# A decoder block on eight cores: the first stage ordered per engine, its norm factor spread by TensorE, and the two ends of the attention stage moved

**Profiler page.** The page is one execution under the profiler, slowest core; times in us unless marked ns, Lnnn a source line. Parts: engine busy times, 40 slices in busy tenths (PEclk is TensorE's granted clock), DMA queues, the critical chain, the costliest instruction groups (busy, mean ns, idle before and its releaser), DMA issues.

```text
span 1353.3 us, 24887 instructions; the slowest of 8 cores (1344.3 to 1353.3 us)
## 1 busy us (share of the span) xinstructions
PE 1300.2 (96%) x9112; PEld 716.8 (53%) x9112; DVE 669.2 (49%) x772; ACT 536.5 (40%) x867; POOL 374.8 (28%) x427
## 2 busy tenths in 40 slices
PE   2969999999999999999999999999999999999997
PEld 1535556766766766766444444544444444444443
DVE  4758993266666666678634446832212432122123
ACT  4724533366676577576421123621112321111111
POOL 3737870055165165151000002611101210000000
PEclk9989999999999999999999999999999999999999
DMA  9576732233144133286351105348744113444111
GB/s 237 179 154 190 191 98 70 54 91 76 41 103 94 41 91 82 48 161 196 78 94 16 20 12 140 141 76 152 134 78 76 47 63 65 77 77 79 27 52 62
DMA packets 65558, 127.38 MB, mean 94 GB/s; under 512 B 5648, under 2 KB 40480, under 8 KB 65312
## 3 DMA queue, kind: packets, MB, share of 16 engines
q0 software_dynamic: 21344, 51.91, 23.4%
q1 hardware_dynamic: 42656, 68.65, 15.6%
q10 hardware_dynamic: 1440, 5.24, 1.3%
HBM read 155.06 MB, written 22.63 MB: 131 GB/s over the span
## 4 chain that ended last, share of the span: by engine, by line
PE 91%; DMA 3%; DVE 2%; issue 2%; ACT 1%; SPq 1%; POOL 0%; DVEq 0%; ACTq 0%; POOLq 0%
PE ps L320 69%; PE ps L1719 11%; PE ps L1405 4%; PE ps L1138 3%; DMA xin<-x_own 2%; PE ps L1113 2%; DMA u<-u_d 1%; PE ps L1708 1%; SPq L443 1%; PE ps L557 1%; PE ps L1601 1%; DVE xsp L760 0%; DVE wcv L744 0%; DMA u_d<-uT 0%; DVE uT L779 0%
## 5 line engine op out<-in xcount | busy, mean ns | idle before, releaser
L320 PE MATMUL ps<-h2T,wf 128*128 128x512 bf16 x1408 | 304.2, 379 | 0.0
L320 PEld LDWEIGHTS ps<-h2T,wf 128*128 128x128 bf16 x1408 | 137.6, 98 | 166.3
L320 PE MATMUL ps<-hT_own,wq 128*128 128x512 bf16 x768 | 176.9, 382 | 3.6 <-DVE qT L1265 2.0
L1772 DVE TENSOR_TENSOR aT<-sgf,ps 128x512 bf16<-128x512 f32 x88 | 60.5, 687 | 237.1 <-PE ps L320 237.1
L1736 ACT ACTIVATE sgf<-ps 128x512 f32<-128x512 f32 x88 | 52.5, 597 | 245.0 <-PE ps L320 245.0
L1719 PE MATMUL ps<-wf,aT 128*128 128x512 bf16 x660 | 144.1, 379 | 0.0
L1306 DVE SCALAR_TENSOR_TENSOR tmp<-ps,bias 128x1024 f32<-128x1024 f32 x96 | 113.0, 1219 | 52.5 <-PE ps L1113 51.8
L320 PE MATMUL ps<-hT_own,wglu 128*128 128x512 bf16 (+1 forms) x640 | 119.6, 341 | 3.0 <-DVE uT L779 2.6
L320 PEld LDWEIGHTS ps<-hT_own,wq 128*128 128x128 bf16 x768 | 71.9, 98 | 86.1 <-issue 8.4
L320 PE MATMUL ps<-hT_own,hT_halo 128*128 128x512 bf16 x512 | 116.3, 380 | 0.0
L320 PE MATMUL ps<-wq,hT_own 128*128 128x128 bf16 x1536 | 105.5, 222 | 0.0
(11 more groups left out here) (151 smaller groups left out, 1789.4 us busy)
## 6 DMA issues: line engine op xcount, KB each, us to landing
wf<-w_f POOLq DMA_DIRECT2D x55, 512.0 KB, 6.3
wq<-w_qkv POOLq DMA_DIRECT2D x12, 768.0 KB, 7.9
xin<-x_own SPq DMA_DIRECT2D x16, 512.0 KB, 11.8
x<-x_own SPq DMA_DIRECT2D x16, 512.0 KB, 17.4
y<-x SPq DMA_DIRECT2D x15, 512.0 KB, 2.6
bias<-bias SPq DMA_DIRECT2D x12, 512.0 KB, 6.4
xin<-x_halo ACTq DMA_DIRECT2D x10, 512.0 KB, 5.7
u_d<-uT SPq DMA_DIRECT2D x8, 520.0 KB, 4.8
```

Of the source, the lines that this page charges most:

```text
L320: ins = e.matmul(out, l, r, start=(start and i == 0), stop=(stop and i == len(pairs) - 1))
L1772: e.tensor_tensor(out=self.aT[:, j, qq * 512:(qq + 1) * 512], in0=self.sgf[n % 2][:, :], in1=self.bank[self.p6_pair(n) + 1][:, :], op=ALU. ...
```

**Timings so far.**

| | before |
|---|---|
| median of 3 runs | 1356.75 us (1355.21 to 1357.28) |
| profiled execution, slowest core | span 1353.3 us |
| PE busy | 1300.2 us (96%) |
| DVE busy | 669.2 us (49%) |
| ACT busy | 536.5 us (40%) |
| POOL busy | 374.8 us (28%) |

**Task.**

```python
def rms_norm(x, g):
    xf = x.astype(jnp.float32)
    y = xf * lax.rsqrt(jnp.mean(xf * xf, axis=-1, keepdims=True) + RMS_EPS)
    return (y * g.astype(jnp.float32)).astype(x.dtype)

# x (1, 16384, 1024) f32, DEPTH 1
h = rms_norm(x, g_pre_mix[l])
z = h @ w_in[l]
q, k, v, glu_in, z_ga, z_gc = jnp.split(z, ...)
y_attn = dilated_attention_mixer(q, k, v, rel_bias_table, w_attn_out[l])   # 3 groups x 8 heads of 64, dilations 1, 4, 16
# conv mixer: u * sigmoid(gate), causal depthwise conv of 31 taps, layer norm, silu, 1024 x 1024 product
y_conv = conformer_conv_mixer(glu_in, b_glu[l], w_dw[l], b_dw[l], g_conv_ln[l], b_conv_ln[l], w_conv_out[l], b_conv_out[l])
merged = jax.nn.sigmoid(z_ga) * y_attn + jax.nn.sigmoid(z_gc) * y_conv
x = x + rms_norm(merged @ w_mix_out[l], g_post_mix[l])
h = rms_norm(x, g_pre_ffn[l])
x = x + rms_norm(swiglu_ffn(h, w_ffn_in[l], w_ffn_out[l]), g_post_ffn[l])  # hidden 2816
```

**Change tried.**

- The norm's factor is read as one row of 1024 values (`grow`), multiplied on TensorE by a row of ones and copied from PSUM to `gbc1` by VectorE; before, a full 128 x 1024 tile was read from DRAM.
- PE, ACT and DVE each have their own order of the first stage's steps: `t` a transpose, `s` a square or scale, `e` an evacuation, `g` a GLU product (`a` and `b` its two parts). The product of block 0 over tokens 0 to 511 comes after four transposes instead of six.
- The GLU weights have a fourth buffer, over the space of `wq`; weights 0, 1 and 2 are read after the powers 0, 1 and 7 instead of 1, 3 and 5; halo tiles 23 and 24 are read after the GLU products of block 2.
- The statistics of the convolution norm move from the end of the first stage to after the first group of attention.
- Gates 0 to 2 are evacuated by ScalarE as exp(-z), all of them; GpSimd adds 1 and takes the power -1. The mix products of gate 0 are issued by VectorE ahead of the last products of the attention norm. The first square after the mix waits for `mT` 30.

```diff
 def evac_on_dve(n):
-    return n % 3 == 2
+    return n % 3 == 2 and n < STEP0[NU]
...
+        self.wg += [over(self.nc, "wglu3", [128, 2, 1024], BF16, self.o_wq + 6144)]
+        self.wg_slot = [0, 1, 2, 3, 0, 1, 2, 0]
...
+    def own_order(self, engine):
+        text = {
+            "PE": "t0 t1 t2 t3 g00 t4 t5 g10 t6 t7 g01 t8 t9 a11 t10 t11 b11 g02 t12 t13 a12 t14 t15 b12 g03 t16 g13 g0h g1h",
+            "ACT": "s0 s1 s2 e0 s3 e2 s4 s5 g00 e4 s6 s7 g10 e6 s8 s9 s10 s11 g01 e8 e10 s12 s13 g11 s14 s15 g02 e12 "
+                   "e14 g12 s16 g03 e16 g13 g0h g1h s17 s18 s19",
+            "DVE": "s0 s1 s2 e1 s3 e3 s4 s5 g00 e5 s6 s7 g10 e7 s8 s9 s10 s11 g01 e9 e11 s12 s13 g11 s14 s15 g02 e13 "
+                   "e15 g12 s16 g03 g13 g0h g1h s17 s18",
+        }[engine]
...
         self.pA_load(e, 0)
-        e.dma_start(out=self.gbc1[:, :], in_=self.gbc_d[:, 3, :]).then_inc(*tk.dma("gbc1", 0))
-        for n in range(1, 6):
+        e.dma_start(out=self.grow[:, :], in_=self.gbc_d[0:1, 3, :]).then_inc(*tk.dma("gbc1", 0))
+        for n in range(1, 4):
             self.pA_load(e, n)
...
+        e.wait_ge(*tk.at("sq", 1))
+        for n in range(4, 6):
+            self.pA_load(e, n)
...
-            if n in (1, 3, 5):
-                load_wg(n // 2)
+            if n in (0, 1, 7):
+                load_wg(min(n, 2))
...
+        e.wait_ge(*tk.at("gone"))
+        e.wait_ge(*tk.at("gbc1"))
+        for half in range(2):
+            ins = e.matmul(self.bank[half][:, :], self.gone[:, :], self.grow[:, half * 512:(half + 1) * 512],
+                           start=True, stop=True)
+        ins.then_inc(*tk.inc("gps"))
...
+        e.wait_ge(*tk.at("gps"))
+        e.tensor_copy(out=self.gbc1[:, :], in_=self.pst[0][:, :]).then_inc(*tk.number("gbs", (), "vset", 1))
...
-                    if n + 5 < 32:
+                    if n + 5 < 32 and not (c == 2 and n > 17):
                         self.pA_load(e, n + 5)
                     square(n + 3)
                     evac(n)
+            if c == 2:
+                self.pA_load(e, 23)
+                self.pA_load(e, 24)
...
+        e.wait_ge(*tk.at("minus"))
+        for it in range(NPRE - 1):
+            for which in range(2):
+                raw = self.gate_raw(it, which)
+                e.wait_ge(*tk.at(*evac_key(STEP0[NU] + 2 * it + which)))
+                e.tensor_scalar(out=raw, in0=raw, scalar1=1.0, scalar2=None, op0=ALU.add
+                                ).then_inc(*tk.number("gate1", (it, which), "vones", 1))
+                e.wait_ge(*tk.at("gate1", it, which))
+                e.tensor_tensor(out=raw, in0=raw, in1=self.stat[:, 3, 61:62].broadcast_to([128, 512]),
+                                op=ALU.pow).then_inc(*tk.number(("sga", "sgc")[which], (it,), "vones", 1))
...
-            e.activation(out=dst, in_=src, func=AF.Identity).then_inc(*tk.inc("pja", i))
+            if u == NU:
+                e.activation(out=dst, in_=src, func=AF.Exp, scale=-1.0).then_inc(*tk.inc("pja", i))
+            else:
+                e.activation(out=dst, in_=src, func=AF.Identity).then_inc(*tk.inc("pja", i))
...
             half = len(work) // 2
             for u, k in work[:half]:
                 self.p2_evac_vector(e, u, k)
+            if G == 0:
+                self.conv_stats(e)
...
         for gi in GROUPS[NG - 1]:
             evac_pv(gi)
+        self.mix_products(e, 0)
         for hp, k in NORM_AT.get(NG, ()):
             self.norm_product(e, hp, k)
```

More of the change, by code:

```diff
@@ L343, in pA_tiles @@
         self.gbc1 = A.alloc("gbc1", [128, 1024], F32)
+        self.grow = over(self.nc, "grow", [1, 1024], F32, self.o_wq)
+        self.gone = over(self.nc, "gone", [1, 128], F32, self.o_wq + 4096)
         self.wtap = [A.alloc("wtap%d" % i, [128, NPH * NM * NPH], F32) for i in range(2)]
@@ L358, in pA_tiles @@
         self.halo_step = {(2 + i * nstep // 15 // 4, i * nstep // 15 % 4): 17 + i for i in range(15)}
[L360 to L372, removed]
+    def own_order(self, engine):
+        text = {
[5 rows of a table added]
+        }[engine]
+        out = []
+        for word in text.split():
+            if word[0] in "gab":
+                out.append((word[0], int(word[1]), -1 if word[2] == "h" else int(word[2])))
+            else:
+                out.append((word[0], int(word[1:])))
+        return out
     def tail_order(self):
@@ L487, in load_wg @@
         def load_wg(c):
-            if c >= 3:
-                e.wait_ge(*tk.at("glu", c - 3, -1))
-            e.dma_start(out=self.wg[c % 3][:, :, :], in_=self.w_glu[c]).then_inc(*tk.dma("wg", c % 3, c))
+            if c >= 4:
+                e.wait_ge(*tk.at("glu", max(k for k in range(c) if self.wg_slot[k] == self.wg_slot[c]), -1))
+            e.dma_start(out=self.wg[self.wg_slot[c]][:, :, :], in_=self.w_glu[c]
+                        ).then_inc(*tk.dma("wg", self.wg_slot[c], c))
         def add(c, q):
@@ L521, in pA_gpsimd @@
         for c in range(2, KC + 2):
-            if c + 2 < KC:
-                load_wg(c + 2)
+            if 3 <= c < KC - 1:
+                load_wg(c + 1)
             if c in (5, 6):
                 u = c - 5
+                e.wait_ge(*tk.at("glu", 3, -1))
                 e.dma_start(out=self.wq[u][:, :, :], in_=self.w_qkv[weight_row(u)]).then_inc(*tk.dma("wq", u, u))
@@ L559, in transposes, with glu @@
             ins.then_inc(*tk.inc("tr", n))
[L561 to L571, removed]
+        def glu(c, tt, parts=(0, 1)):
+            if 0 in parts:
+                if tt == 0:
+                    e.wait_ge(*tk.at("wg", c))
+                if (c, tt) == (0, 0):
+                    e.wait_ge(*tk.at("gbs"))
+                if (c, tt) in self.slot_of and self.slot_of[(c, tt)] >= 2:
+                    e.wait_ge(*tk.at("u", *self.slots[self.slot_of[(c, tt)] - 2]))
+                k = 16 if tt < 0 else 4 * tt + 3
+                if c < 2:
+                    e.wait_ge(*tk.at(self.pA_ht(k), k))
+                    e.wait_ge(*tk.at(self.pA_ht(k - 1), k - 1))
+            for which in parts:
                 ins = self.mm(e, self.glu_out(c, tt, which),
-                              [(self.wg[c % 3][:, which, kc * 128:(kc + 1) * 128],
+                              [(self.wg[self.wg_slot[c]][:, which, kc * 128:(kc + 1) * 128],
                                 self.hT_own[:, kc, 128 - HALO if tt < 0 else 128 + tt * 512:128 + (tt + 1) * 512])
                                for kc in range(KC)])
-            ins.then_inc(*tk.inc("glu", c, tt))
+            if 1 in parts:
+                ins.then_inc(*tk.inc("glu", c, tt))
         def sums(m):
@@ L615, in conv @@
                 sums(m - 2)
+        e.wait_ge(*tk.at("gone"))
[4 more added lines that the diff above has]
+        ins.then_inc(*tk.inc("gps"))
         e.wait_ge(*tk.at("identb"))
-        for step in self.own_order():
+        for step in self.own_order("PE"):
             if step[0] == "t":
                 transposes(step[1])
+            elif step[0] == "g":
+                glu(step[1], step[2])
             else:
-                glu(step[1], step[2])
+                glu(step[1], step[2], (0,) if step[0] == "a" else (1,))
         for c in range(2, KC):
@@ L687, in pA_scalar @@
         e.wait_ge(*tk.at("table"))
[L688 to L693, removed]
+        for step in self.own_order("ACT"):
+            if step[0] == "s":
+                square(step[1])
+            elif step[0] == "e":
                 evac(step[1])
@@ L756, in scale @@
             if n == 0:
-                e.wait_ge(*tk.at("gbc1"))
+                e.wait_ge(*tk.at("gbs"))
             if n >= 4:
@@ L797, in pA_vector @@
         e.memset(self.nhalf[:, :], -0.5).then_inc(*tk.number("nhalf", (), "vset", 1))
+        e.memset(self.gone[:, :], 1.0).then_inc(*tk.number("gone", (), "vset", 1))
         e.memset(self.one[:, :], 1.0).then_inc(*tk.number("one", (), "vset", 1))
@@ L808, in pA_vector @@
                             op=ALU.add).then_inc(*tk.number("mask", (i - 1,), "vset", 1))
[L809 to L813, removed]
+        e.wait_ge(*tk.at("gps"))
+        e.tensor_copy(out=self.gbc1[:, :], in_=self.pst[0][:, :]).then_inc(*tk.number("gbs", (), "vset", 1))
+        for step in self.own_order("DVE"):
+            if step[0] == "s":
+                scale(step[1])
+            elif step[0] == "e":
                 evac(step[1])
@@ L839, in pA_vector @@
                 squares(step[1], step[2])
[L840 to L848, removed]
     def p2_tiles(self):
@@ L889, in p2_gpsimd @@
         e.memset(self.V[0][:, :, 1, :], 1.0).then_inc(*tk.inc("vones", 0))
+        e.memset(self.stat[:, 3, 61:62], -1.0).then_inc(*tk.number("minus", (), "vones", 1))
         e.wait_ge(*tk.at("conv", KC - 1, 3))
@@ L1205, in p2_scalar @@
         tk = self.tk
+        e.activation(out=self.stat[:, 3, 62:63], in_=self.one[:, 0:1], func=AF.Exp).then_inc(*tk.inc("table2"))
         for G in range(NG):
@@ L1220, in p2_scalar @@
```

(56 more changed lines are left out.)

**Forecast.** The prediction took the kernel to be bound by TensorE, busy for 1300.2 of 1353.3 us. Its terms, 5 + 4 + 1 + 4 = 14 us, less about 1 us, led from 1356.75 to 1344 us, between 1336 and 1352.

**Outcome.** Slower: a run takes 35.7% more time than it did.

The changed kernel took 1906.38 us, median of 4 runs (1839.52 to 1963.27), beside 1355.98 us before; the ratio is 1.3568, 95% interval 1.3531 to 1.3605.

What follows compares the result with a forecast made beforehand.

Steps and rivals of the forecast that it cites:

- way to the other side: Mix: GpSimd powers too late or orders stalling, u re-read end unchanged; 3 us per late gate, 1361 us; slower chance 0.04.
- The first stage: Before attention, bound by arrivals: 5 us for factor row and early GLU product, 4 us re-read of u, 1 us clock.
- Less traffic ahead of the token tiles: First stage: factor row takes 512 KB off the queue, about 2 us; 5 us counted together with the early GLU product.
- a GLU product after four transposes: First stage: fills idle TensorE time, worth up to 4.1 us; 5 us counted together with the factor row.
- A shorter wait for the re-read of u: Behind block 2's GLU products: TensorE's 10.2 us wait some 4 us shorter, with two halo loads held back.
- Clock given back by the shorter wait: Around the wait for u, where 0.56 is granted: a shorter wait should give back 1 us.
- The ends of attention: Statistics moved: most of 2.0 us wait at start; early mix products: most of 3.1 us at end; 4 us for both.
- The starting point: Whole kernel: TensorE busy 1300.2 of 1353.3 us, idle almost all in first 95 us; only first stage and attention's ends can give.

Runs made afterwards that it cites:

- the old gates: Changed kernel with gates evacuated raw by ScalarE and VectorE, Sigmoid on ScalarE in the mix stage, nothing on GpSimd for them: 1354.75 us, ratio 0.9991.

**Why the prediction was wrong.**

**The cause of the outcome.** The change makes the sigmoid of gates 0 to 2 from exp(-z) by adding 1 and taking the power -1 on GpSimd. A power of 128x512 takes 82 us there, and there are six on one engine, one after the other: 492 us. The first starts at 645.8 us, about 25 us before TensorE runs dry, and the last ends at 1146.0 us; TensorE waits 463.6 us for the mix products in between. With a multiplication in place of the power, all else equal, the instruction took 1.04 us and the kernel 1351.27 us, 0.9953 of the time before. With this part alone on the kernel before it took 1822.9 us. So the power is needed for the loss, and this part of the change is enough for it.

**The step that failed** is a price. The prediction named these powers as its way to the other side, at 3 us lost per gate over three gates, and gave slower by over 0.2% a chance of 0.04. A gate has two powers and cost 164 us. The 3 us was taken from no row. It is near the price of two other two-input instructions of that shape there: a multiplication took 1278 ns on the page before. Rows of the same function were at hand. The kernel before has an add and a power of one column each for every token tile (ns min/median/max):

```profile
L481 POOL TENSOR_SCALAR stat<-stat x32: 220/222/1431, 7.2 to 175.6; 128x1 f32<-128x1 f32 x32
...
L484 POOL TENSOR_TENSOR stat<-stat,nhalf x32: 567/567/1654, 7.6 to 177.1; 128x1 f32<-128x1 f32 x32
```

At the median the power takes 0.35 us more than the add. If that is a cost per column, 512 columns are 179 us; if it is a cost per instruction, nearly nothing. One column can't tell, and the measured 0.16 us per column, the same with 256 and 512 of them, lies between. With a spread from 1 to 179 us per instruction on the path to the mix stage, a chance of 0.04 wasn't to be defended.

The Trainium skill, "GPSIMD Engine Reference", section "Instruction dispatch", says that GpSimd runs an instruction as a software loop over the elements, and section "Elementwise — side-by-side cycle accounting" gives about 2.6 cycles per element for a two-input add. At the page's 1.2 GHz that is an estimate of 1.1 us for 512 columns; the multiplication agrees with 1.04 us, and the power is 79 times as slow, so a cost of the loop for adding is no cost for other functions.

**The first stage, 10 us forecast, was wrong as well.** The kernel before with the new first stage alone took 1359.02 us, 1.0033 (1.0017 to 1.0050). The terms one by one:

- Less traffic ahead of the token tiles by reading the factor as one row, and a GLU product after four transposes that fills idle time, 5 us together: not there. TensorE now waits 4.8 us for the row and takes 3.75 us to spread it, so the first transposes begin at 11.45 instead of 10.78 us. The first GLU product does start earlier, at 19.42 instead of 26.21 us, and up to 72 us TensorE's idle time fell by 5 us on the slowest core. But its busy time rose by as much, from 46.8 to 51.8: the spreading is new work, and the first and third products took 5.59 and 6.55 us for 16 matmuls, where most take 3.62 and none had taken over 4.33 on that core before. Around the third the granted clock was 0.53, about the lower of its two levels (1.2 of 2.4 GHz). Around the first the profile has it at 1.00, and why that one took 5.59 us stays open. The product of block 2 that follows the halo parts ended at 71.3 us, before at 70.9. The forecast put nothing against the filled time for spreading or for slower products.
- A shorter wait for the re-read of u, 4 us: that wait vanished, but a new one of 7.4 us took its place, for the gated GLU output `uT` that VectorE writes. The squares of tiles 17 and 18 come later in ScalarE's order, so GpSimd's 10.3 us of convolution weights run behind them, beside VectorE's set-up; before, they had ended at 69.4 us, ahead of it. There two casts of 128x64 took 2.17 and 2.39 us instead of 0.20, a scaling 3.24 instead of 1.28. With the old gates and the weights put ahead of the powers of these tiles, the wait was at most 3.8 us and two executions took 1350.3 and 1351.96 us. Also, 10.2 us was the wait of the slowest core and one other; on five cores it was 2.9 to 4.2 us, so there was less to win than the forecast took.
- Clock given back by the shorter wait, 1 us: on two cores at most. From 72 to 100 us the granted clock rose from 0.82 to 0.88 on the two cores that had waited 10.2 us. On the other six it had been 0.88 to 1.00 and was 0.83 to 0.88.

The Trainium skill, "GPSIMD Engine Reference", section "Key points", says that GpSimd shares its SBUF interfaces with VectorE, with contention for VectorE instructions that have two SBUF inputs or run in a 2-port mode. The trace agrees for the scaling, which has two inputs, at 3.24 against 1.28 us.

**The ends of attention, 4 us forecast, came out in part.** At its start the statistics were to leave VectorE's path; the waits of 2.0 and 1.7 us there are gone. At its end the early mix products were to remove most of a wait of 3.1 us, and by themselves they removed nothing: with the old gates it was 2.5 to 4.0 us by core, before 2.5 to 3.2. With the gates on GpSimd and multiplications for the powers it was 0.6 us on every core. So that part of the forecast hung on gates that are ready early, and the powers made them late. The first stage alone stood at 1.0033 of the time before and the kernel with the moved ends and old gates at 0.9991, about 5.7 us between them. These two were measured on different chips, and they also differ in ScalarE's order within attention, so the 5.7 us is no exact price of the ends.

The starting point, that TensorE's idle time bounds what can be gained, held. It bounds no loss. And the idle time did not lie almost all in the first 95 us, as the prediction said: 36 of 53 us did.

**What to carry to other kernels.**

Price each new instruction by a row of the same function on the same engine, at more than one size; where the only row has one column, the cost per column is open, and the bound belongs in the range. On GpSimd keep powers to statistics of a column, where 0.57 us is fine. When waits are filled, compare the busy time too, as the filled work can run slower. When an engine's order changes, look at which instructions it now runs beside on GpSimd and VectorE, not only at who waits for whom.

**What the runs showed that I had not expected.**

- A power on GpSimd costs 0.16 us per column of 128 partitions: 82 us for 512 columns, 41.2 for 256; a multiplication with the same operands costs 1.04 us for 512.
- GpSimd's weights of 128x1280, 10.3 us in four instructions, stretched two casts of 128x64 on VectorE from 0.20 to 2.17 and 2.39 us and a step on 128x8 from 0.18 to 0.92. Copies of the same size in f32 right after them, when the weights had ended, took 0.18.
- While TensorE waited for the gates its granted clock was 0.50, the lower level of 1.2 GHz, and the first eight matmuls behind the first wait took 3.57 us instead of 1.89, at 0.50 as well.
- Two cores of one die were granted 0.81 from 100 to 250 us in the profiled execution of the changed kernel and ended 20 us behind the rest; TensorE was busy for 149.6 of these 150 us on both. What brought it on stays open.
